# Delta-rule passes: four per-head sums from data split in two fp32r parts, and the key's squares taken one pass ahead

### Which function is being tuned?

```python
kk = heads(k * k_k)
kk = kk / jnp.maximum(jnp.sqrt(jnp.sum(kk * kk, axis=-1, keepdims=True)), 1e-12)
k = k * (1.0 + (a - 1.0) * k_a)
rh, kh, vh, ah = heads(r), heads(k), heads(v), heads(a)
y = rwkv7_recurrence(rh, heads(decay), kh, vh, -kk, kk * ah)
mean = jnp.mean(y, axis=-1, keepdims=True)
var = jnp.mean(jnp.square(y - mean), axis=-1, keepdims=True)
y = ((y - mean) * lax.rsqrt(var + LNX_EPS)).reshape(B, S, R) * lnx_g + lnx_b
bonus = (jnp.sum(rh * kh * r_k, axis=-1, keepdims=True) * vh).reshape(B, S, R)
return (y + bonus) * g * jax.nn.silu(z)
```

### What was edited?

Each of the four sums of a pass was one fp32 product. Now the data is split: ScalarE writes its high part (fp32r, `s_hi`), VectorE the rest (`s_lo`), and TensorE adds the products of both with an fp32r copy of the block matrix. The key times k_k, its squares and their low part are made at the end of the pass ahead. The key's sum comes right behind the transposes of v, ahead of the fills; the bonus sum comes behind the operand products and the first transposes. The fills before the two sums at the end of a pass are longer, that behind them shorter. To make room for the two parts the work buffer is shorter by 640 columns, and some tiles in it lie elsewhere.

```diff
-        WKN = 9920
+        WKN = 9280
         wk = sb("wk", [P, WKN])
+        sp_r = sb("sp_r", [P, 2, T], F32R)
+        blk_r = sb("blk_r", [P, P], F32R)
+        s_hi, s_lo = sp_r[:, 0, :], sp_r[:, 1, :]
...
+        def sum_low(d, x):
+            return d.tensor_tensor(s_lo, x, s_hi.bitcast(F32), ALU.subtract)
+
+        def rw_key(d, p):
+            d.wait_ge(rw_in, 3 * p + 2)
+            d.tensor_scalar(w["kk"], w["k"], vcol(V_KK, p), None, ALU.mult).then_inc(rw_kk, 1)
+            d.wait_ge(rw_sq, 2 * p + 1)
+            sum_low(d, w["bonus"]).then_inc(rw_sl, 1)
+
         def rw_dve(d, link, p, nxt):
...
-            d.tensor_scalar(w["kk"], w["k"], vcol(V_KK, p), None, ALU.mult).then_inc(rw_kk, 1)
             d.wait_ge(rw_sg, p + 1)
...
             d.tensor_tensor(w["kh"], w["k"], w["lw"], ALU.mult).then_inc(rw_op, 1)
+            d.wait_ge(rw_sq, 2 * p + 2)
+            sum_low(d, w["lc"]).then_inc(rw_sl, 1)
             aside(d, p, 0)
             d.wait_ge(rw_bm, p + 1)
             d.tensor_tensor(w["bonus"], banks[6][:, :], w["v"], ALU.mult).then_inc(rw_bn, 1)
...
             ys, cn = w["ys"], w["lc"]
+            d.wait_ge(rw_yc, p + 1)
+            sum_low(d, ys).then_inc(rw_sl, 1)
             d.wait_ge(rw_mu, p + 1)
             d.scalar_tensor_tensor(cn, banks[6][:, :], -1 / CH, ys, ALU.mult, ALU.add).then_inc(rw_cn, 1)
             if not nxt:
+                d.wait_ge(rw_cs, p + 1)
+                sum_low(d, w["kk"]).then_inc(rw_sl, 1)
                 xb_add(d, 2)
                 return
             rw_inputs(d, link, p + 1, 0)
+            d.wait_ge(rw_cs, p + 1)
+            sum_low(d, w["kk"]).then_inc(rw_sl, 1)
             rw_root(d, link, p)
             rw_norm(d, link, p)
             rw_inputs(d, link, p + 1, 1)
             rw_inputs(d, link, p + 1, 2)
+            rw_key(d, p + 1)
             rw_z(d, p + 1)
...
+        def head_sum(pe, to):
+            pe.matmul(to[:, :], blk_r[:, :], s_hi, start=True, stop=False)
+            return pe.matmul(to[:, :], blk_r[:, :], s_lo, start=False, stop=True)
...
-            fill(1)
-            pe.wait_ge(evac, 8 * p + (N_RWKV + 6))
             pe.wait_ge(rw_in, 3 * p + 3)
             for b in range(NB):
                 ins = pe.transpose(banks[7][:, b * P:(b + 1) * P], w["v"][:, b * P:(b + 1) * P], ident[:, :])
             ins.then_inc(rw_tv, 1)
-            fill(5)
-            pe.wait_ge(rw_sq, p + 1)
-            pe.matmul(banks[5][:, :], w["blk"], w["bonus"], start=True, stop=True).then_inc(rw_n2, 1)
-            fill(16)
-            pe.wait_ge(rw_rk, p + 1)
-            pe.matmul(banks[6][:, :], w["blk"], w["lc"], start=True, stop=True).then_inc(rw_bm, 1)
-            fill(8 if nxt else 6)
+            pe.wait_ge(rw_sl, 4 * p + 1)
+            head_sum(pe, banks[5]).then_inc(rw_n2, 1)
+            fill(1)
+            pe.wait_ge(evac, 8 * p + (N_RWKV + 6))
+            fill(29 if nxt else 27)
...
             transposes(5, lambda b: w["bh"][:, b * P:(b + 1) * P])
+            pe.wait_ge(rw_sl, 4 * p + 2)
+            head_sum(pe, banks[6]).then_inc(rw_bm, 1)
             fill(5)
...
-            fill(5)
-            pe.wait_ge(rw_yc, p + 1)
-            pe.matmul(banks[6][:, :], w["blk"], w["ys"], start=True, stop=True).then_inc(rw_mu, 1)
-            fill(4)
-            pe.wait_ge(rw_cs, p + 1)
-            pe.matmul(banks[7][:, :], w["blk"], w["kk"], start=True, stop=True).then_inc(rw_vr, 1)
+            fill(7 if nxt else 6)
+            pe.wait_ge(rw_sl, 4 * p + 3)
+            head_sum(pe, banks[6]).then_inc(rw_mu, 1)
+            fill(7 if nxt else 3)
+            pe.wait_ge(rw_sl, 4 * p + 4)
+            head_sum(pe, banks[7]).then_inc(rw_vr, 1)
             if nxt:
                 fill(128)
...
+            act.wait_ge(rw_kk, p + 1)
+            act.activation(w["bonus"], w["kk"], ACT.Square)
+            act.activation(s_hi, w["kk"], ACT.Square).then_inc(rw_sq, 1)
             act.wait_ge(rw_lm, p + 1)
...
-            act.wait_ge(rw_kk, p + 1)
-            act.activation(w["bonus"], w["kk"], ACT.Square).then_inc(rw_sq, 1)
             hi(0)
...
             hi(1)
+            act.wait_ge(rw_rk, p + 1)
+            act.activation(s_hi, w["lc"], ACT.Copy).then_inc(rw_sq, 1)
             rw_silu(act, p)
...
             for e in range(2):
-                ins = act.activation(ys4[:, :, e], banks[2 + e][:, 0:HB].rearrange("p (b t) -> p b t", b=NB), ACT.Copy)
+                of = banks[2 + e][:, 0:HB].rearrange("p (b t) -> p b t", b=NB)
+                act.activation(ys4[:, :, e], of, ACT.Copy)
+                ins = act.activation(s_hi.rearrange("p (b e t) -> p b e t", b=NB, e=2)[:, :, e], of, ACT.Copy)
             ins.then_inc(rw_yc, 1)
...
             act.wait_ge(rw_cn, p + 1)
-            act.activation(w["kk"], w["lc"], ACT.Square).then_inc(rw_cs, 1)
+            act.activation(w["kk"], w["lc"], ACT.Square)
+            act.activation(s_hi, w["lc"], ACT.Square).then_inc(rw_cs, 1)
```

More of the change, by code:

```diff
@@ L220, in program @@
         m |= cut(wk, [("ta", 1152), ("kst", 1024), ("ua", 512), ("ub", 512), ("ugb", 512), ("ph", 512),
-                      ("t1", 512), ("t2", 512), ("hs", 512), ("yg", 512), ("kk", NCH)])
+                      ("hs", 512), ("yg", 512), ("t1", 512), ("t2", 512), ("kk", NCH)])
         PW = 3 * SP_
@@ L1456, in program @@
         rw_bm = sem("rw_bm")
+        rw_sl = sem("rw_sl")
         rw_op = sem("rw_op")
@@ L1498, in program @@
         a_zs = sem("a_zs")
-        xt = cut(wk[:, 6560:], [("rcos", T), ("rsin", T), ("zt2", T), ("zt3", T), ("bias", 1280), ("st", 32)])
+        xt = cut(wk[:, XT_AT:], [("rcos", T), ("rsin", T), ("zt2", T), ("zt3", T), ("bias", 1280), ("st", 32)])
         def aside(d, p, i):
@@ L1988, in program @@
         at = cut(g1[:, 3584:], [("s0", 1280), ("s1", 1280), ("p0", 1280), ("vt1", T)])
-        at |= {"p1": wk[:, 6560:6560 + 1280], "vt0": w["a"], "zs0": w["t1"], "zs1": w["bonus"],
+        at |= {"p1": wk[:, XT_AT:XT_AT + 1280], "vt0": w["a"], "zs0": w["t1"], "zs1": w["bonus"],
                "in0": wk[:, 704:704 + 3 * T], "sw0": wk[:, 3146:3146 + 2 * T],
                "in1": g2[:, 0:3 * T], "sw1": g2[:, 3 * T:5 * T]}
-        p2 = [w["u"][:, 0:T], wk[:, 5706:5706 + 768]]
+        p2 = [w["u"][:, 0:T], w["lsl"], wk[:, 0:2 * P], wk[:, 2 * P:3 * P]]
         def at_out(p):
@@ L2107, in at_p @@
             if h % 3 == 2:
-                return p2[0] if kb == 0 else p2[1][:, p_tri[kb] - T:p_tri[kb] - T + n]
+                return p2[kb]
             return at[f"p{h % 3}"][:, p_tri[kb]:p_tri[kb] + n]
@@ L2505, in _ @@
                 make_hi(act, n + 1, (n + 1) % 2, (n + 1) // 2)
+            act.wait_ge(p6_in, 96)
+            act.activation(blk_r[:, :], w["blk"], ACT.Copy)
             with act.Fori(0, 7) as p:
@@ L2585, in _ @@
                 rw_inputs(d, link, 0, i)
+            rw_key(d, 0)
             rw_z(d, 0)
@@ L2672 @@
 LP_FO, LP_LORA, LP_LAST = 3, 6, 9
+XT_AT = 5920
 LAG = 3
```

### Where does the old version spend its time?

One profiled execution on the slowest core, in us unless ns is written; L12 is line 12 of the kernel. 1 busy time (PEld: TensorE's weight loads), 2 busy tenths in 40 slices (PEclk: granted clock), 3 DMA queues, 4 the chain that ended last, 5 costly groups with the idle time before them and its releaser, 6 DMA issues.

```text
span 3092.2 us, 53339 instructions
## 1 busy us (share of the span) xinstructions
PE 3001.3 (97%) x21200; PEld 2376.6 (77%) x21200; DVE 1320.5 (43%) x2128; ACT 1159.0 (37%) x1581; POOL 1629.0 (53%) x1351
## 2 busy tenths in 40 slices
PE   7899999999899999999999989999999999998997
PEld 5778788888678888888888867777777777775686
DVE  8788861120443222231331046346345355355712
ACT  5455653243543232332343253243243243234521
POOL 4455544454667777777764454443443444344252
PEclk9999999999899999999999999999999999998999
DMA  4566773242222222222222242222222222224522
GB/s 170 178 197 193 207 201 143 95 151 95 70 91 100 85 88 98 89 88 85 92 95 82 96 157 98 76 98 86 83 92 75 87 100 77 90 75 140 168 107 95
DMA packets 128903, 347.32 MB, mean 112 GB/s; under 512 B 61920, under 2 KB 64992, under 8 KB 98288
## 3 DMA queue, kind: packets, MB, share of 16 engines
q1 hardware_dynamic: 128752, 345.08, 33.5%
HBM read 305.41 MB, written 34.90 MB: 110 GB/s over the span
## 4 chain that ended last, share of the span: by engine, by line
PE 76%; issue 9%; POOL 8%; DVE 4%; ACT 2%; DMA 1%; SPq 0%; POOLq 0%; DVEq 0%; ACTq 0%
PE bank L192 22%; PE bank L194 21%; PE bank L193 21%; POOL wlo L169 6%; PE bank L1406 1%; PE bank L1388 1%; PE bank L1744 1%; PE bank L1755 1%; PE bank L2057 1%; POOL wk L640 1%; PE bank L1397 1%; PE bank L1723 0%; PE bank L2131 0%; PE bank L2097 0%; DMA wraw<-in_wall_dram 0%
## 5 line engine op out<-in xcount | busy, mean ns | idle before, releaser
L169 POOL TENSOR_TENSOR wlo<-wraw,whi 128x512 fp32r<-128x512 f32 (+1 forms) x896 | 1175.3, 1342 | 1217.2 <-ACT whi L164 1217.1
L192 PE MATMUL bank<-rhi,whi 128*128 128x512 f32 x3632 | 1470.2, 405 | 45.7 <-POOL wlo L169 27.0
L194 PE MATMUL bank<-rhi,wlo 128*128 128x512 f32 x3632 | 1420.6, 391 | 0.0
L193 PE MATMUL bank<-rlo,whi 128*128 128x512 f32 x3632 | 1420.2, 391 | 0.0
L192 PEld LDWEIGHTS bank<-rhi,whi 128*128 128x128 f32 x3632 | 684.3, 188 | 227.4 <-issue 51.1
L194 PEld LDWEIGHTS bank<-rhi,wlo 128*128 128x128 f32 x3632 | 684.5, 188 | 146.0
L193 PEld LDWEIGHTS bank<-rlo,whi 128*128 128x128 f32 x3632 | 685.2, 189 | 142.9 <-issue 11.8
L164 ACT ACTIVATE whi<-wraw 128x2048 fp32r<-128x2048 f32 (+2 forms) x227 | 428.1, 1886 | 483.2 <-PE bank L194 305.1
L1180 POOL TENSOR_TENSOR wraw<-wraw,vec 128x512 f32<-128x512 f32 x248 | 252.1, 1047 | 0.0
L957 DVE TENSOR_TENSOR ssum<-ssum,wk 128x512 f32<-128x512 f32 x28 | 20.6, 737 | 278.1 <-ACT wk L947 278.1
L947 ACT ACTIVATE wk<-bank 128x512 f32<-128x512 f32 x32 | 27.8, 870 | 218.0 <-PE bank L194 218.0
(11 more groups left out here) (378 smaller groups left out, 2981.3 us busy)
## 6 DMA issues: line engine op xcount, KB each, us to landing
wraw<-in_wall_dram SPq DMA_DIRECT2D x223, 1024.0 KB, 4.9
g<-in_bmat_dram SPq DMA_DIRECT2D x16, 512.0 KB, 3.9
g<-scr_e SPq DMA_DIRECT2D x128, 64.0 KB, 3.2
scr_a<-ssum SPq DMA_DIRECT2D x24, 256.0 KB, 2.1
g<-in_xp_dram SPq DMA_DIRECT2D x4, 1024.0 KB, 10.7
g<-in_cmat_dram SPq DMA_DIRECT2D x16, 256.0 KB, 7.2
scr_u<-wk SPq DMA_DIRECT2D x16, 256.0 KB, 2.7
scr_y<-wk SPq DMA_DIRECT2D x16, 256.0 KB, 3.1
```

The lines of the kernel that those rows point to most:

```text
L169: ins = pool.tensor_tensor(wlo[:, slot, c], wraw[:, slot, c], whi[:, slot, c].bitcast(F32), ALU.subtract)
L192: pe.matmul(out[:, :], whk, rhi[:, k, :], start=(k == first), stop=False)
L193: pe.matmul(out[:, :], whk, rlo[:, k, :], start=False, stop=False)
L194: ins = pe.matmul(out[:, :], wlk, rhi[:, k, :], start=False, stop=(k == last))
```

### How fast was the old version?

| | |
|---|---|
| median of 3 runs | 3095.05 us (3089.12 to 3098.42) |
| the profiled execution | 3093.94 us, span 3092.2 us |
| TensorE clock granted in it | 0.988 of full speed |
| TensorE busy | 3001.3 us, 97% |
| VectorE, ScalarE, GpSimd busy | 43%, 37%, 53% |
| chain that ended last | PE 76%, issue 9%, POOL 8%, DVE 4%, ACT 2% |

### Faster or slower?

New time over old: 1.0057, so slower.

| | before | after |
|---|---|---|
| median of 5 runs | 3095.41 us (3089.12 to 3098.42) | 3111.87 us (3107.29 to 3122.41) |
| ratio | 1 | 1.0057, 95% interval 1.0046 to 1.0068 |
| span of the profiled execution | 3092.2 us | 3111.6 us |
| TensorE busy | 3001.3 us | 2996.9 us |

The kernel became slower by 16.5 us, and the profiled execution by 19.4 us. TensorE has less to do and waits more. Nearly all of it lies in the seven full passes (the first seven of the eight, those that also make the inputs of the next one). The line runs twice in a pass, half a microsecond apart.

What follows compares the result with a forecast made beforehand. The prediction took TensorE to bound the kernel in the eight delta-rule passes. From 3095 us it took off 13.4 for cheaper sums and added 4 for a new operand wait: 3085.7, given as 3086 us, range 3079 to 3096.

Steps and rivals of the forecast that it cites:

- Fewer cycles for the four sums: Each per-head sum on TensorE falls from 0.87 to 0.45 us, saving 1.7 us a pass, 13.4 us in eight passes.
- The operands' wait: TensorE reaches the operand products 1.3 us earlier, VectorE's chain shortens about 0.5 us: new wait about 0.5 us a pass, 4 in all.
- The end of the pass: The two low parts at the pass's end are covered: fills of 4.8 us against a chain of about 4.1 us.
- The first level: VectorE's later work slips about 2 us, within 2.44 us of room between its transpose's end and the first level.
- The key's low part, made before the pass begins: The low part for the key's sum is ready before the pass begins; no cost was put on it.
- The way to a slower kernel that was named: Operands, first level and centred values miss their fills: 2.5 us a pass, 20 against 13.4 saved, 3102 us; slower 0.09.

### Why was the prediction wrong?

It said 3086 us with a range of 3079 to 3096 and gave a slower kernel 9 in 100; the kernel took 3111.87 us against 3095.41 (ratio 1.0057). The main cause is a wait that the prediction did not have: 2.30 us in each of the seven full passes (16.1 us in the table of waits), in which TensorE cannot begin the last projection tile of a pass because VectorE has not yet evicted the next key from the accumulation bank that this tile needs. With that eviction and the work that comes with it (the key's shift mix) put ahead of the reciprocal of the root and the norm on VectorE, and nothing else altered, the changed kernel took 3087.92 us beside 3090.89 us for the kernel before.

- **Fewer cycles for the four sums: right.** The claim was 0.42 us a sum, 1.7 us a pass, 13.4 us in all. An undisturbed pass went from 117.50 to 119.31 us with two waits. The one for the operands cost 1.00 us, the one at the last tile 2.46 us (from the step ahead of it to the next are 3.14 us, less a step of 0.68). So 117.50 + 1.00 + 2.46 - 119.31 = 1.65 us were saved. A second kernel bears this out: with the sums put back to one fp32 product each in the changed kernel, a pass took 1.52 us more although it waited 0.15 us less for the operands, 1.67 us in all, and the kernel 11 us more. The Trainium skill's page "FP8 and Floating Point Precision", section "TensorE Precision Notes", says that true fp32 goes through the array in four passes; the trace agrees, as the fp32 sum takes 0.87 us, 3.8 times one fp32r product of 0.227 us.
- **The operands' wait: right in kind, too small in size.** TensorE was to wait about 0.5 us a pass for the operands of the delta rule's first products, which VectorE makes; it waits 1.00 us, 8.2 us in all. Two terms were off. TensorE comes there 1.55 us earlier, not 1.3: beside 0.42 us for the key's sum it is spared not 0.87 but about 1.14 us for the bonus sum, whose fp32 product costs more than the key's in the trace of before (from the product's place at 1914.75 to 1916.12 us, less one product of 0.227). VectorE's chain got shorter by 0.36 us (from 25.96 to 25.60 us behind the start of a pass), not 0.5; among other things, one of its operations now takes 1.66 us in place of 0.69. Of the 0.28 us of room, 0.09 us are the handover, which is still there behind the wait: 1.55 - 0.36 - 0.28 + 0.09 = 1.00.
- **The end of the pass: the step that failed.** Fills are steps of the projection tiles that TensorE does while other engines work. The prediction asked whether the fills of 7 and 7 steps cover the chains to the mean and the variance sum, and put the end of the pass at no cost. They do cover them; neither sum waits in the full passes. It did not ask what stands behind the variance sum. The fills are as many as before in the pass, but five of them changed sides: they now come ahead of the variance sum and no longer behind it. That puts square root, reciprocal and norm up to 5 x 0.68 = 3.4 us later against the tiles. Measured are 3.33 us: the reciprocal began 22.33 us ahead of the next pass before (2344.41 and 2366.74 us), and now 21.46 us (in the third pass), of which 2.46 are the wait. Before, the eviction of the key ended at 2355.27 us and the last tile began at about 2355.83 (16 steps of 0.682 us ahead of the next pass's start): 0.56 us of room. From the reciprocal's start to the eviction's end VectorE takes 10.24 us now, 0.62 less than the 10.86 before. With 0.14 us from the eviction's end to TensorE's start, 3.33 - 0.62 - 0.56 + 0.14 = 2.29 us, the wait of 2.30 us. The kernel before with these fills lengthened alone, in fp32 and with nothing else changed, took 3112.53 us beside 3090.89, with the same wait of 2.28 us in seven places. That one edit makes a loss as large as the whole change did.
- **The first level: right.** The prediction had VectorE's work behind the operands slip by about 2 us, with enough room ahead of the first level of the delta rule's small products. TensorE had no wait there in the full passes.
- **The key's low part, made before the pass begins: right.** TensorE did not wait for it in any pass.
- **The way to a slower kernel that was named** had 20 us lost to missed fills at operands, first level and centred values, for 3102 us. The places were not the right ones: of those only the operands cost anything in the full passes, 7.2 us, and the larger loss came from an eviction that the prediction never placed. That 20 us is near the size of that loss is chance.
- **A cost that followed from the wait.** In three of the seven passes TensorE ran at half its clock right behind the wait: steps of 1.11, 1.28 and 1.28 us in place of 0.68, 1.6 us each time, 5 us in all. With the key's shift mix ahead no full pass has such a stretch.

The account of the seven full passes in the two profiles: 7 x 2.46 = 17.2 us at the last tile, 7.2 us for the operands (1.25 in the first pass, 1.0 in the others), about 5 us at half clock and 0.8 us more of idle time in the middle of the passes (at L1836, see the last section), less 7 x 1.65 = 11.6 us, makes 18.6 us, against 18.7 us measured. As the 1.65 us come from one of these passes, the account tests only what differs between the passes.

### What carries over to other kernels?

Where fills of independent work hide a chain, a fill moved from behind a product to ahead of it delays everything that waits for that product, although the sum of the work is the same. So check a longer fill from both ends: whether it covers the chain ahead, which buffers the work behind it frees, and when TensorE wants them. An eviction that frees a bank belongs in the first gap of its engine (here the 2.42 us in which VectorE waited for the square root), not behind the long chain that follows. And when a wait goes, the next one may take most of the gain: with two fill steps put ahead of the operands, the wait of 1.00 us went and one of 0.53 us for the low part of a tile's weights came.

### What did the runs show of the hardware?

- A wait of 2.3 us can cost more than itself. Over the profiles of the four kernels that have it in all full passes (28 passes, one execution of each kernel), 11 of these waits were followed by a stretch at a granted clock of half (the 1.2 GHz level); in the 21 full passes of the three kernels without it there was none. In the changed kernel the granted clock was 0.59 from 2364 to 2368 us, right behind such a wait. In the kernel with the key's shift mix ahead it was 1.00 over a whole pass, its last tile included:

```profile
2364.00:2368.00 4.00, 4.00 (x12) 0.59 0.23 96
```

```profile
2126.22:2242.97 116.75, 115.75 (x1134) 1.00 0.25 88
```

  The Trainium skill's page "TensorE: Matmul & The Clock Gate", Part 1, describes a clock gate that halves the clock with little recent activity; the trace agrees in the two levels and in the order, idle time first. Why 17 of the 28 waits had no such stretch behind them stays open.
- VectorE's operations with two SBUF inputs (128x512) took 0.69 us alone and up to 1.79 us while GpSimd made low parts, and those with an input from a PSUM bank kept 0.69 us. The norm shows it: in the changed kernel its first and third operation took 1.54 and 1.66 us, and the two last, when GpSimd had stopped, 0.69 us each. It adds to the time until the key's bank is free in both kernels (1.19, 1.66 and 1.67 us before), so it doesn't make the new wait. The Trainium skill's page "SBUF — State Buffer", section "Who interferes with whom", says that such a VectorE instruction contends with a GpSimd instruction that reads SBUF; the durations agree.
- Left open: TensorE's idle time at L1836, marked "issue", of up to 1.49 us in some passes of the kernel before, the changed one and three of the experiments. What TensorE waits for there the profile doesn't show. The two kernels with two fill steps more ahead of the operands have none in their full passes; whether that order makes them vanish was not tried apart.
